# First pair at a norm's border: its second half of tokens in two parts, 192 and 128 columns

### What is the reference?

```python
def rms_norm(x, g):
    xf = x.astype(jnp.float32)
    y = xf * lax.rsqrt(jnp.mean(xf * xf, axis=-1, keepdims=True) + RMS_EPS)
    return (y * g.astype(jnp.float32)).astype(x.dtype)

def swiglu(h, w_in, w_out):
    gate, up = jnp.split(h @ w_in, 2, axis=-1)
    return (jax.nn.silu(gate) * up) @ w_out

def macaron_half(x, g_pre, g_post, w_in, w_out):
    return x + FFN_RES_SCALE * rms_norm(swiglu(rms_norm(x, g_pre), w_in, w_out), g_post)

for layer in range(DEPTH):                       # DEPTH 2
    xp = macaron_half(xp, ng[0], ng[1], ffn_w_in[layer, 0], ffn_w_out[layer, 0])
    ...                                          # the mixer: h @ w_in, its own work, @ w_out
    xp = xp + rms_norm(mp, ng[3])
    xp = macaron_half(xp, ng[4], ng[5], ffn_w_in[layer, 1], ffn_w_out[layer, 1])
```

### What was edited?

In the first pair with a norm ahead of it, the second half of tokens is done in two parts: columns 320 to 511 for both c, when four tiles are there, and then columns 512 to 639 for both c, when all five are. The counts of finished products follow the last part. The first pairs without a norm ahead of them (`m` is None) keep two halves of 320.

```diff
-            for h in range(2):
+            parts = ((0, 0, HALF, 3), (1, HALF, SEQ, 4), (1, SEQ, TOK, 5)) if m is not None else \
+                ((0, 0, HALF, 0), (1, HALF, TOK, 0))
+            for h, lo, hi, tiles in parts:
                 if m is not None:
-                    pe.wait_ge(s_alo, 5 * m + (5 if h else 3))
+                    pe.wait_ge(s_alo, 5 * m + tiles)
                 for c in range(2):
                     for k in range(KD):
                         if m is not None and h == 0 and (c, k) in TURN_AT:
                             pe_turn(pe, m, 3 + c)
                         for w, a in ((pair_hi, act_hi), (pair_hi, act_lo), (pair_lo, act_hi)):
-                            mm = pe.matmul(ps[:, 2 * c + h, 0:HALF], w[c][:, k, :],
-                                           a[:, k, h * HALF:(h + 1) * HALF],
+                            mm = pe.matmul(ps[:, 2 * c + h, lo - h * HALF:hi - h * HALF], w[c][:, k, :],
+                                           a[:, k, lo:hi],
                                            start=(k == 0 and w is pair_hi and a is act_hi),
                                            stop=(k == KD - 1 and w is pair_lo))
-                    if h:
+                    if hi == TOK:
                         mm.then_inc(s_pair_mm[c], 1)
```

### What did one profiled run look like?

How to read it: one execution, slowest core, us unless ns; L and a number is a source line. 1 busy time by engine, 2 the same in 40 slices (tenths; PEclk the granted TensorE clock), 3 DMA queues, 4 the chain that set the end, 5 groups by cost and what they waited for, 6 DMA issues and landing times.

```text
span 2817.6 us, 46216 instructions
## 1 busy us (share of the span) xinstructions
PE 2667.4 (95%) x19617; PEld 2426.2 (86%) x19617; DVE 1033.7 (37%) x1387; ACT 883.2 (31%) x1431; POOL 98.9 (4%) x88
## 2 busy tenths in 40 slices
PE   7999999999987888899999999999999989999998
PEld 7998998997656776799899889989989768988997
DVE  3232234323535663523222352322243364223234
ACT  3321223221434553433122343212233343321222
POOL 0000001000001210100000100000010010000001
PEclk9999999999898999999999999999999999999999
DMA  3231222222170003122222222222223212222222
GB/s 123 74 97 58 74 67 75 75 74 76 40 237 19 3 5 84 60 74 67 90 67 74 90 60 74 86 65 74 72 77 98 68 60 66 75 86 64 74 74 83
DMA packets 279809, 208.66 MB, mean 74 GB/s; under 512 B 24292, under 2 KB 236414, under 8 KB 279688
## 3 DMA queue, kind: packets, MB, share of 16 engines
q1 hardware_dynamic: 279688, 206.91, 24.6%
HBM read 199.85 MB, written 7.03 MB: 73 GB/s over the span
## 4 chain that ended last, share of the span: by engine, by line
PE 59%; DVE 5%; ACT 3%; DMA 2%; issue 1%; SPq 0%; ACTq 0%; DVEq 0%
PE ps L448 32%; PE ps L484 18%; PE ps L468 3%; DMA row_raw<-in_ffn_w_out_dram 1%; DVE row_lo L437 1%; PE ps L1775 1%; PE ps L1795 1%; PE ps L1786 1%; DVE pair_lo L410 1%; PE ps L802 1%; PE ps L1719 0%; DMA row_raw<-in_even_w_out_dram 0%; ACT row_hi L429 0%; PE ps L1732 0%; DVE y L656 0%
## 5 line engine op out<-in xcount | busy, mean ns | idle before, releaser
L448 PE MATMUL ps<-act_hi,pair_hi 128*128 128x320 f32 x2976 | 678.9, 309 | 5.5 <-DVE pair_lo L410 5.5
L448 PE MATMUL ps<-act_hi,pair_lo 128*128 128x320 f32 x2976 | 678.0, 309 | 0.0
L448 PE MATMUL ps<-act_lo,pair_hi 128*128 128x320 f32 x2976 | 677.8, 309 | 0.0
L448 PEld LDWEIGHTS ps<-act_hi,pair_hi 128*128 128x128 f32 x2976 | 497.3, 188 | 7.0 <-issue 7.0
L448 PEld LDWEIGHTS ps<-act_lo,pair_hi 128*128 128x128 f32 x2976 | 497.9, 188 | 0.0
L448 PEld LDWEIGHTS ps<-act_hi,pair_lo 128*128 128x128 f32 x2976 | 497.4, 188 | 0.0
L410 DVE TENSOR_TENSOR pair_lo<-pair_raw,pair_hi 128x1024 fp32r<-128x1024 f32 x206 | 254.7, 1240 | 532.0 <-ACT pair_hi L406 532.0
L484 PE MATMUL ps<-row_hi,hid_hi 128*128 128x512 f32 x880 | 346.4, 394 | 13.8 <-issue 7.7
L484 PE MATMUL ps<-row_hi,hid_lo 128*128 128x512 f32 x880 | 344.3, 391 | 0.0
L484 PE MATMUL ps<-row_lo,hid_hi 128*128 128x512 f32 x880 | 344.3, 391 | 0.0
L429 ACT ACTIVATE row_hi<-row_raw 128x512 fp32r<-128x512 f32 x228 | 141.5, 629 | 407.3 <-DMA row_raw<-in_ffn_w_out_dram 259.6
(11 more groups left out here) (381 smaller groups left out, 2630.8 us busy)
## 6 DMA issues: line engine op xcount, KB each, us to landing
pair_raw<-in_ffn_w_in_dram SPq DMA_DIRECT2D x176, 512.0 KB, 3.8
row_raw<-in_ffn_w_out_dram SPq DMA_DIRECT2D x176, 256.0 KB, 2.9
pair_raw<-in_even_w_in_dram SPq DMA_DIRECT2D x22, 512.0 KB, 3.8
norm_buf<-in_norm_g_dram SPq DMA_DIRECT2D x12, 512.0 KB, 4.4
y<-in_cache_fox_k_dram SPq DMA_DIRECT2D x4, 1024.0 KB, 7.2
y<-in_cache_fox_v_dram SPq DMA_DIRECT2D x4, 1024.0 KB, 6.6
norm_buf<-in_cache_fox_k_dram SPq DMA_DIRECT2D x4, 1024.0 KB, 7.8
norm_buf<-in_cache_fox_v_dram SPq DMA_DIRECT2D x4, 1024.0 KB, 5.4
```

Source lines behind the costliest of these rows:

```text
L448: mm = pe.matmul(ps[:, 2 * c + h, 0:HALF], w[c][:, k, :], a[:, k, h * HALF:(h + 1) * HALF], start=(k == 0 and w is pair_hi and a is act_hi ...
```

### How fast was the old version?

| | before |
|---|---|
| time, median of 3 runs | 2816.41 us (2812.91 to 2818.57) |
| the profiled execution's own time | 2819.35 us |
| its span | 2817.6 us |
| mean granted TensorE clock | 0.978 |
| PE busy | 2667.4 us (95%) |
| PEld (weight loads) busy | 2426.2 us (86%) |
| DVE busy | 1033.7 us (37%) |
| ACT busy | 883.2 us (31%) |
| share of the chain that ended last: PE | 59% |
| of that L448 (`pe_pair`) / L484 (rows) / L468 (`pe_first_pair`) | 32% / 18% / 3% |

### What happened to the run time?

Change in run time: +0.84%.

| | before | changed |
|---|---|---|
| time, median | 2817.49 us (2812.91 to 2819.86) | 2840.56 us (2836.5 to 2844.7) |
| ratio, 95% interval | | 1.0084 (1.007 to 1.0099) |
| span of the profiled execution | 2817.6 us | 2839.2 us |

The changed kernel is slower by 23 us. In a second set of runs it took 2840.13 us against 2818.11, a ratio of 1.0087 (1.0074 to 1.0100).

The account below looks back on a forecast made before the run. At borders TensorE is held first by VectorE, then by itself; c = 0's completion counts. It ends 3.0 us later at each of six borders, 18 us in all, giving 2834 us, range 2824 to 2846, slower 0.92.

Parts of the forecast that it names:

- The idle of 1.21 us is filled: At a border, the 192-column products need only tile 3, which is ready, so they fill TensorE's 1.21 us wait for tile 4.
- A product of 192 or of 128 columns costs 0.108 us each: In the split second half, either width costs an estimated 0.108 us, no cheaper than its weight load; 72 products take 7.8 us.
- first rival: Product time shrinks with columns to 0.088 and 0.059 us: 5 us lost in all, 2821.5 us; within 0.2% given 0.07.
- second: Each piece of the split second half costs 0.147 us like the full products: about 2851 us; no separate chance given.
- c = 0's late end sets the next pair: At a border, c = 0 completes 3.0 us later than before, and the unchanged chain behind it delays the next pair.
- All six borders have this shape: Every border loses the same 3.0 us, 18 us in all, which the PE-bound stages behind do not give back.
- The sum: Six borders at 3.0 us each lose 18 us in all; no size for lost clock is included.
- a longer idle ahead of the next pair may cost some clock: At the borders, a longer TensorE idle before the next pair may also lower its clock; no size or chance given.

### Why was the prediction right, and where two of its steps missed?

**The main cause.** The changed kernel took 2840.56 us against 2817.49, slower by 23 us, mainly because the split makes weight block c = 0 complete later at each border, the place where a norm's output meets the first pair of weight blocks. The chain from c = 0's last product to the next pair (ScalarE's table load, activation and split, and VectorE's low part, 4.6 us) then ends later, and TensorE waits for it. Before, c = 0 was complete 24 products of 0.149 us, 3.6 us, after the last tile's low part. Now it takes 72 products of 0.111 us, 8.0 us, from a start only 1.21 us earlier, as all of both weight blocks' 192-column products come ahead of its end. At five of the six borders the next pair begins 3.13 to 3.15 us later, at the even mixer's 1.44, which sums to 17.2 us. With the same 96 products, only ordered so that both pieces of c = 0 come first, the time was 2821.65 us against 2818.59, a ratio of 1.001 (1.000 to 1.002), and the borders' sum fell from 17.2 to 7.2 us: the order is most of the loss. The 7.2 that stay are the products that the split adds, less the idle that they fill.

**The idle of 1.21 us is filled: right.** The second half begins while VectorE still makes the last tile's low part. With both parts made to wait for all five tiles each border grew by another 1.32 us and the time to 2853.45 us, so the early start is a gain, and it was outweighed.

**A product of 192 or of 128 columns costs 0.108 us each: right, at 0.111.** The prediction took this from the spacing of transposes and weight loads of 128 columns, and not from the columns streamed. That 192 and 128 columns cost the same excludes its first rival, a time in proportion to the columns, and 0.111 its second, 0.147 us for every piece. With only 64 weight columns in two of three products the starts fell to 0.09 us apart at 192 token columns and 0.06 to 0.07 at 128, while full products kept 0.11. So at 192 and at 128 token columns the pace is set by the 128 weight columns. That it is their load, and not the output rows, which are as many and were halved with them, is argued and not shown by that run. The Trainium skill, page "TensorE: Matmul & The Clock Gate", section "LDWEIGHTS (loading the stationary operand)", states that a load's time goes by its columns, at columns / 1.2 ns. By that, an estimate, 128 columns take 107 ns, and the spacing of 0.111 us in the trace agrees with it. Cutting a product's tokens from 320 to 192 and 128 turned 0.149 us into twice 0.111: 48 x 0.073 = 3.5 us a border more of TensorE, against 1.21 won.

**c = 0's late end sets the next pair: right at five borders.** Forecast 3.0 us later, measured 3.13 to 3.15. The idle ahead of the next pair grew from 0.92 to 1.76 us at the last border, as c = 1 has only 2.7 us of products left to cover a chain of 4.6.

**"All six borders have this shape": wrong at one.** At the even mixer's border the next pair was held before by a transfer of weights and not by c = 0. The timeline of before, then of the changed kernel:

```profile
515.04 1.06 ACT L406 ACTIVATE pair_hi<-pair_raw 128x1024 fp32r<-128x1024 f32 x1 [1.58 <-DMA pair_raw<-in_even_w_in_dram]
516.14 1.23 DVE L410 TENSOR_TENSOR pair_lo<-pair_raw,pair_hi 128x1024 fp32r<-128x1024 f32 x1 [7.24 <-ACT pair_hi L406]
```

```profile
518.68 0.70 ACT L887 ACTIVATE qk<-ps 128x640 f32 x1 [6.40 <-PE ps L470]
519.28 1.05 ACT L406 ACTIVATE pair_hi<-pair_raw 128x1024 fp32r<-128x1024 f32 x1
...
521.15 0.14 PEld L857 LDWEIGHTS ps<-ident,f_all 42*128 42x128 f32 x1
```

Before, ScalarE waited 1.58 us for the transfer ahead of the split; after, it splits right behind its activation, the chain has no table load, and TensorE is still at its own products and two transposes. There the loss is 1.44 us. Five borders lost some 0.15 us more than the 3.0 forecast and this one 1.56 less, so that the misses partly cancel: the sum is 17.2 us, near to 6 x 3.0 = 18.

**The sum: 18 us forecast, 23 measured, and the difference is only in part accounted for.** The prediction said that a longer idle ahead of the next pair may cost some clock, but gave that no size, so its sum holds nothing for it. Some 5 us lie outside the borders' sum of 17.2; that the time still fell within the forecast range is owed to the width of the range. In the profiled executions TensorE's clock falls to half, the lower of its two levels, in more places than before, and each costs 1.5 us.

- Behind a border, in the next pair: none before, and one and two of five in the two traces of the changed kernel. There 960 products took 142.60 us against 141.06.
- In the first half of tokens, ahead of the part that was changed: at two of the five borders after the first one before, at three and four in the two traces of the changed kernel. There the stretch from the border's first product to the end of tile 4's transposes took 8.99 us at a granted clock of 0.81, against 7.46 at 1.00:

```profile
2134.98:2143.97 8.99, 8.99 (x56) 8.97 (x56) 5.88 (x7) 2.47 (x4) 0.96 (x1) 0.81 0.36 110
```

```profile
2120.64:2128.10 7.46, 7.46 (x56) 7.45 (x56) 5.78 (x7) 2.36 (x4) 0.96 (x1) 1.00 0.26 77
```

(the border of the gMLP mixer, changed and then before). That is two and four places more, some 3 and 6 us, where the two traces have 4.4 and 3.3 us outside the borders' sum; the rest of the difference was not traced to its places.

The half clock behind a border goes with the idle ahead of the next pair. It is seen behind none of 20 borders in the four kernels where that idle is at most 0.94 us (the kernel before, the two with c = 0's pieces first, and the one with the idle filled), behind three of ten at 1.75 to 1.78 us (the changed kernel), and behind five of five at 2.47 to 2.49 us (64 weight columns in two of three products). With both parts waiting for all five tiles it is also five of five: there the idle is 1.75 to 1.79 us, and TensorE has also idled 1.05 us ahead of the second half.

What this is worth in time is not shown. Filling the idle with transposes of no use left no such place behind a border in the profiled execution, yet the time was 2839.73 us against 2840.13. Why the clock falls more often in the first half, which the change leaves alone, stays open.

### What carries over to other kernels?

Before a product is cut into narrower ones to fill a wait, compare the pieces with what the weights they each repeat cost: here 128 weight columns set 0.111 us, so cutting 320 tokens in two cost 0.073 us a product, 3.5 us at a border, to fill 1.21. Then ask which product releases the longest chain behind it, and keep that one's last piece early: with c = 0's pieces first, the same cut cost 3 us in all and not 23. A longer idle of TensorE may cost more than its own length, so give the clock a term in the sum: here a stretch at half clock, 1.54 us, followed behind three of ten. A wait seen at one border is to be looked up at each: one of six was held by a transfer.

### What was not expected of the hardware?

TensorE's clock fell to half behind idles of 1.8 us, and not behind those of 0.9, in the traces here: behind three of ten borders of the changed kernel (1.75 to 1.78 us), and behind none of ten in the kernel before and the one with c = 1's second half in one piece (0.86 to 0.94 us).

Executions of one kernel also differ more with the granted clock than expected: with the idle filled, one took 2828.86 us at a mean clock of 0.984 and another 2851.62 at 0.974.
